# Chunked mixers: all chunk sums first, a state kept per chunk, outputs in one block, and mLSTM's gates in the SSD stage

### What does this kernel compute?

```python
# HGRN2, one chunk; SSD and mLSTM have the same form
o = (jnp.einsum('bhtk,bhkv->bhtv', qc * jnp.exp(b), s)
     + jnp.einsum('bhts,bhsv->bhtv', att, vc))
s = (jnp.exp(b[:, :, -1, :])[..., None] * s
     + jnp.einsum('bhsk,bhsv->bhkv', kc * jnp.exp(b[:, :, -1:, :] - b), vc))
# SSD: y = exp(cum) * (c @ h) + att @ x;  h = exp(cum[-1]) * h + (x * w_end) @ b   (h is 64 x 128 a head)
# mLSTM, besides its matrix cm: a normaliser nm and a running maximum
m = b + jnp.maximum(mm[..., None], lax.cummax(igc - b, axis=2))
w_in = jnp.exp(b + mm[..., None] - m)
nq = w_in * jnp.einsum('bhtk,bhk->bht', qc, nm) + jnp.sum(wts, axis=-1)
h = num / jnp.maximum(jnp.abs(nq), jnp.exp(-m))[..., None]
w_end = jnp.exp(b[..., -1:] - b + igc - m_end[..., None])
```

### Which lines change?

In HGRN2, SSD and mLSTM the chunk sums of all four chunks are computed first, each to its own columns of PSUM. VectorE then makes the four states one after another, each kept in a place of its own, with a copy in place of the step from a cleared state. The outputs of the chunks follow in one block; those of the first chunk have no product with a state. In SSD the three states are turned in one block, and the turned sample states, the sample sums and the last VectorE steps are put in another order. mLSTM's input weights, end weights and stabiliser (subtractions on VectorE, exponentials on ScalarE) stand in the SSD stage. The calls of `products` and `logits` are placed anew, and their number stays the same.

```diff
+        def chunk_state(c):
+
+            return Sp[:, c % 2, :, 64 * (c // 2 % 2):64 * (c // 2 % 2) + 64]
+
+        ssd_states = tt(3).rearrange("p q t -> p (q t)")[:, 0:512].rearrange("p (c q n) -> p c q n", c=2, q=2)
+
+        def ssd_state(c):
+
+            return ssd_states[:, c - 1] if c < 3 else Sp[:, c % 2, :, :]
+
+        def ssd_turned(c):
+
+            at = (8 * NT, 8 * NT + 256, 9 * NT)[c - 1]
+            return scr[:, at:at + 256].rearrange("p (q t) -> p q t", q=2)
+
...
-                    if 1 <= n <= 8:
+                    if 2 <= n <= 9:
                         products(1)
+                    if n in (1, 2, 3, 4, 5, 6, 7, 8, 10):
                         logits(1)
                     if n:
                         n, b, q = n - 1, (n - 1) // 2, (n - 1) % 2
...
-                pe.wait_ge(*hg_dve.at(l, "zero"))
-
-                def chunk(c, steps, dve, V_, A_, X_, K_):
-                    S = Sp[:, c % 2, :, 0:64]
+
+                def chunk_sums(steps, V_, K_):
+                    for c in range(NPB):
+                        for q in range(2):
+                            for i in range(2):
+                                last = mmul(Q1[LN[i], q, 66 * c:66 * c + 64], K_[LN[i], q, tk(c)], V_[LN[i], q, tk(c)], start=True, stop=True)
+                                if steps is ml_pe:
+                                    last = mmul(Q1[LN[i], q, 66 * c + 64:66 * c + 65], K_[LN[i], q, tk(c)], ONES[LN[i], 0:1],
+                                                start=True, stop=True)
+                        last.then_inc(*steps.did(l, f"k{c}"))
+
+                def chunk_out(c, dve, V_, A_, X_):
+                    S = chunk_state(c)
                     if c:
                         pe.wait_ge(*dve.at(l, f"s{c - 1}"))
                     for q in range(2):
                         for i in range(2):
-                            mmul(Q0[LN[i], q, tk(c)], V_[LN[i], q, tk(c)], A_[LN[i], q, tk(c)], start=True, stop=False)
-                        for i in range(2):
+                            last = mmul(Q0[LN[i], q, tk(c)], V_[LN[i], q, tk(c)], A_[LN[i], q, tk(c)], start=True, stop=(c == 0))
+                        for i in range(2 if c else 0):
                             last = mmul(Q0[LN[i], q, tk(c)], S[LN[i], q, :], X_[LN[i], q, tk(c)], start=False, stop=True)
-                    if steps is ml_pe:
-
+                    if dve is ml_dve:
                         for q in range(2):
                             for i in range(2):
-                                mmul(Q2[LN[i], q, tk(c)], ONES[LN[i], 0:64], A_[LN[i], q, tk(c)], start=True, stop=False)
-                            for i in range(2):
-                                last = mmul(Q2[LN[i], q, tk(c)], nst[LN[i], c % 2, q:q + 1].to_broadcast([64, 64]),
+                                last = mmul(Q2[LN[i], q, tk(c)], ONES[LN[i], 0:64], A_[LN[i], q, tk(c)], start=True, stop=(c == 0))
+                            for i in range(2 if c else 0):
+                                last = mmul(Q2[LN[i], q, tk(c)], nst[LN[i], c % 4, q:q + 1].to_broadcast([64, 64]),
                                             X_[LN[i], q, tk(c)], start=False, stop=True)
-                    last.then_inc(*steps.did(l, f"o{c}"))
-                    for q in range(2):
-                        for i in range(2):
-                            last = mmul(Q1[LN[i], q, 0:64], K_[LN[i], q, tk(c)], V_[LN[i], q, tk(c)], start=True, stop=True)
-                            if steps is ml_pe:
-                                last = mmul(Q1[LN[i], q, 64:65], K_[LN[i], q, tk(c)], ONES[LN[i], 0:1], start=True, stop=True)
-                    last.then_inc(*steps.did(l, f"k{c}"))
-
-                for c in range(NPB):
-                    chunk(c, hg_pe, hg_dve, VT, ATT, QEh, KWh)
-                sample_out(Q0, VT, ATT, sth, QEh).then_inc(*hg_pe.did(l, "os"))
+                    return last
+
+                chunk_sums(hg_pe, VT, KWh)
+                chunk_out(0, hg_dve, VT, ATT, QEh)
+                sample_out(Q0, VT, ATT, sth, QEh)
+                for c in range(1, NPB):
+                    last = chunk_out(c, hg_dve, VT, ATT, QEh)
+                last.then_inc(*hg_pe.did(l, "os"))
...
-                pe.wait_ge(*sd_dve.at(l, "xx"))
-                pe.wait_ge(*sd_dve.at(l, "zero"))
+                products(1)
+                logits(1)
+                for c in range(1, NPB):
+                    if c == 1:
+                        pe.wait_ge(*sd_dve.at(l, f"s{NPB - 1}"))
+                    for q in range(2):
+                        last = nc.tensor.transpose(Q2[:, q, 128 * c:128 * c + 128], ssd_state(c)[:, q, :], ID[:, :])
+                    last.then_inc(*sd_pe.did(l, f"t{c}"))
+                products(1)
+                logits(1)
                 for c in range(NPB):
-                    S = Sp[:, c % 2, :, :]
                     if c:
-                        pe.wait_ge(*sd_dve.at(l, f"s{c - 1}"))
+                        pe.wait_ge(*sd_act.at(l, f"t{c}"))
                     for q in range(2):
-                        last = nc.tensor.transpose(Q2[:, q, 0:128], S[:, q, :], ID[:, :])
-                    last.then_inc(*sd_pe.did(l, f"t{c}"))
-                    pe.wait_ge(*sd_act.at(l, f"t{c}"))
-                    for q in range(2):
-                        mmul(Q1[:, q, tk(c)], HT[:, q, :], C[:, 4 + q, tk(c)], start=True, stop=True)
+                        if c:
+                            mmul(Q1[:, q, tk(c)], ssd_turned(c)[:, q, :], C[:, 4 + q, tk(c)], start=True, stop=True)
                         for i in range(2):
                             last = mmul(Q0[LN[i], q, tk(c)], XT[LN[i], q, tk(c)], AT[LN[i], q, tk(c)], start=True, stop=True)
                     last.then_inc(*sd_pe.did(l, f"y{c}"))
-                    products(1)
-                    logits(1)
-                    for q in range(2):
-                        for i in range(2):
-                            last = mmul(Q2[LN[i], q, 128:256], XW[LN[i], q, tk(c)], BTK[LN[i], q, c, :], start=True, stop=True)
-                    last.then_inc(*sd_pe.did(l, f"k{c}"))
                 Q2f = Q2[:, :, :].rearrange("p a (b n) -> p (a b) n", n=128)
-                for q in range(2):
-                    pe.wait_ge(*sd_dve.at(l, "ss0" if q else f"s{NPB - 1}"))
+
+                def sample_turn(q):
                     for b in range(NB):
                         last = nc.tensor.transpose(Q2f[:, b, :], sts[:, q, b, :], ID[:, :])
                     last.then_inc(*sd_pe.did(l, f"t_{q}"))
-                    pe.wait_ge(*sd_act.at(l, f"t_{q}"))
+
+                def sample_y(q):
                     for b in range(NB):
                         cols = slice(SEQ + DS * b, SEQ + DS * (b + 1))
-                        last = mmul(Q1[:, q, cols], HTS[:, b, :], C[:, 4 + q, cols], start=True, stop=True)
+                        mmul(Q1[:, q, cols], turned_s[q][:, b, :], C[:, 4 + q, cols], start=True, stop=True)
                     for i in range(2):
                         last = mmul(Q0[LN[i], q, SEQ:T], XT[LN[i], q, SEQ:T], AT[LN[i], q, SEQ:T], start=True, stop=True)
                     last.then_inc(*sd_pe.did(l, f"y_{q}"))
-                    logits(1)
+
+                def sample_sums(q):
                     for b in range(NB):
                         for i in range(2):
                             last = mmul(Q2f[LN[i], b, :], XWX[LN[i], q, b, :], BTK[LN[i], q, NPB, :], start=True, stop=True)
                     last.then_inc(*sd_pe.did(l, f"k_{q}"))
+
+                sample_turn(0)
+                products(1)
+                logits(1)
+                pe.wait_ge(*sd_act.at(l, "t_0"))
+                sample_turn(1)
+                sample_y(0)
+                products(1)
+                logits(1)
+                pe.wait_ge(*sd_act.at(l, "t_1"))
+                pe.wait_ge(*sd_dve.at(l, "xx"))
+                sample_sums(0)
+                sample_y(1)
+                logits(1)
+                pe.wait_ge(*sd_dve.at(l, "ss0"))
+                sample_sums(1)
                 logits(1)
...
-                pe.wait_ge(*ml_dve.at(l, "kw0"))
+                pe.wait_ge(*ml_dve.at(l, "kw"))
                 pe.wait_ge(*ml_act.at(l, "vt"))
-                pe.wait_ge(*ml_dve.at(l, "zero"))
-                for c in range(NPB):
-                    chunk(c, ml_pe, ml_dve, VTm, WT, QW, KWm)
-                    products(1 if c else 2)
-                    logits(1)
+                chunk_sums(ml_pe, VTm, KWm)
+                chunk_out(0, ml_dve, VTm, WT, QW)
                 sample_out(Q0, VTm, WT, stm, QW)
                 for q in range(2):
                     for i in range(2):
@@ -941,19 +984,25 @@
                         for i in range(2):
                             last = mmul(Q2[LN[i], q, cols], stn[LN[i], q, b:b + 1].to_broadcast([64, 64]), QW[LN[i], q, cols],
                                         start=False, stop=(b == NB - 1))
```

(183 more changed lines are left out.)

44 lines of the change are left out of this document (16 added, 28 removed).

### What did one profiled run look like?

The page is one execution under the profiler, slowest core; times in us unless marked ns, Lnnn a source line. Parts: engine busy times, 40 slices in busy tenths (PEclk is TensorE's granted clock), DMA queues, the critical chain, the costliest instruction groups (busy, mean ns, idle before and its releaser), DMA issues.

```text
span 2409.4 us, 51415 instructions
## 1 busy us (share of the span) xinstructions
PE 2255.9 (94%) x23818; PEld 1529.5 (63%) x23818; DVE 574.8 (24%) x1240; ACT 411.0 (17%) x867; POOL 24.8 (1%) x48
## 2 busy tenths in 40 slices
PE   7998988899999999998988799999999999999987
PEld 5766665566776766766665566665566656666555
DVE  4443442341000024443442342001000010100103
ACT  3212420111000013212520212111111111110111
POOL 0000000000000000000000000000000000000000
PEclk9999988899999999998988899999999999999998
DMA  6221111143333333221112135698988989899850
GB/s 249 82 87 47 66 59 64 57 154 123 122 122 114 132 122 140 85 73 61 53 63 72 53 120 193 230 392 318 351 334 316 377 308 358 330 342 346 311 232 22
DMA packets 64557, 426.51 MB, mean 177 GB/s; under 512 B 7792, under 2 KB 10096, under 8 KB 20304
## 3 DMA queue, kind: packets, MB, share of 16 engines
q1 hardware_dynamic: 60224, 409.66, 45.3%
q0 software_dynamic: 3424, 12.76, 1.4%
q10 hardware_dynamic: 688, 0.72, 0.1%
HBM read 415.54 MB, written 7.58 MB: 176 GB/s over the span
## 4 chain that ended last, share of the span: by engine, by line
PE 90%; DVE 7%; ACT 2%; issue 1%; DMA 0%; DVEq 0%; ACTq 0%
PE PJ L530 31%; PE Q L1035 16%; PE Q L530 8%; PE Q L1063 5%; PE Q L1064 4%; PE Q L1036 3%; PE PJ L627 3%; PE Q L542 2%; PE Q L1081 2%; PE Q L1012 2%; PE Q L515 1%; PE Q L537 1%; PE PJ L1044 1%; PE Q L606 1%; PE Q L789 1%
## 5 line engine op out<-in xcount | busy, mean ns | idle before, releaser
L530 PE MATMUL PJ<-u,ring 128*128 128x320 f32 x2400 | 700.2, 448 | 19.6 <-DVE u L1595 15.9
L530 PEld LDWEIGHTS PJ<-u,ring 128*128 128x128 f32 x2400 | 468.9, 197 | 226.2 <-issue 44.3
L1035 PE MATMUL Q<-ring,mix 128*32 128x256 f32 (+1 forms) x4224 | 292.9, 361 | 0.9 <-ACT mix L1480 0.9
L1036 PE MATMUL Q<-mix 128*32 128x256 f32 (+1 forms) x1344 | 283.3, 363 | 0.0
L1035 PEld LDWEIGHTS Q<-ring,mix 128*32 128x32 f32 x4224 | 167.7, 110 | 80.6 <-DVE mix L2139 12.7
L1036 PE MATMUL Q<-ring,mix 128*32 128x256 f32 (+1 forms) x960 | 199.0, 362 | 0.0
L1035 PE MATMUL Q<-mix 128*32 128x256 f32 (+1 forms) x2688 | 190.5, 364 | 0.0
L2139 DVE TENSOR_TENSOR mix<-mix,Q 128x256 f32<-128x256 f32 (+1 forms) x72 | 28.7, 399 | 672.9 <-PE Q L1036 402.2
L1036 PEld LDWEIGHTS Q<-mix 128*32 128x32 f32 x1344 | 141.3, 109 | 11.1
L530 PE MATMUL Q<-u,ring 128*128 128x320 f32 x544 | 147.4, 432 | 0.0
L1035 PEld LDWEIGHTS Q<-mix 128*32 128x32 f32 x2688 | 104.4, 109 | 64.7 <-DVE mix L2139 8.3
(11 more groups left out here) (383 smaller groups left out, 2238.4 us busy)
## 6 DMA issues: line engine op xcount, KB each, us to landing
ring<-in_slabs_dram SPq DMA_DIRECT2D x123, 1024.0 KB, 4.8
ring<-in_xslabs_dram SPq DMA_DIRECT2D x110, 1024.0 KB, 7.1
mix<-in_xslabs_dram SPq DMA_DIRECT2D x106, 1024.0 KB, 7.6
ring<-in_xslabs_dram SPq DMA_DIRECT2D x38, 768.0 KB, 5.5
mix<-in_xslabs_dram SPq DMA_DIRECT2D x26, 768.0 KB, 5.9
sts<-in_st_ssd_dram POOLq DMA_DIRECT2D x2, 1024.0 KB, 8.8
out_ssd_s_dram<-sts POOLq DMA_DIRECT2D x2, 1024.0 KB, 4.1
cst<-in_cst_dram SPq DMA_DIRECT2D x1, 1678.0 KB, 14.8
```

The costliest lines, as they stand in the source:

```text
L530: last = mmul(out, w[:, k - k0, j * 128:(j + 1) * 128], rhs[:, k, :], start=(start and k == k0), stop=(stop and k == k1 - 1))
L1035: mmul(out[TW * t:TW * t + TW, :], xg[:, k, TW * t:TW * t + TW], wa[:, k, :], start=(k == 0), stop=(k == KT - 1))
L1036: last = mmul(out[3 * TW:, :], xg[:, k, TW * a:TW * a + TW], wb[:, k, :], start=(k == 0), stop=(k == KT - 1))
```

### How fast was the old version?

| what | value |
|---|---|
| median time of 3 runs | 2412.71 us (2406.49 to 2414.23) |
| time of the profiled execution, its span | 2411.27 us, 2409.4 us |
| mean granted clock of TensorE | 0.958 |
| TensorE busy | 2255.9 us, 94% |
| TensorE weight load busy | 1529.5 us, 63% |
| VectorE, ScalarE busy | 574.8 us (24%), 411.0 us (17%) |
| the chain that ended last | PE 90%, DVE 7%, ACT 2% |
| layer 0, 180 to 560 us: TensorE's waits in SSD for turned states (ACT copy, L883), and for the last state (L897) | 1.9 us in 4, 0.8 us in 1 |
| the same window: waits in HGRN2 and mLSTM chunks (L818) for states of L1851; for branch tiles (L627) | 2.2 us in 3; 1.4 us in 2 |
| the pair of SSD products with a turned state (L883) | 0.43 us |
| one logit tile (L530 x16) and one branch tile (L627 x4) at full clock | 4.47 us, 1.34 us |
| granted clock in 1190-1250, 1250-1310, 1310-1370 us (the same mixers in layer 1) | 0.86, 0.89, 0.81 |

### Did it help?

Faster: a run takes 1.7% less time than it did.

The changed kernel takes 2370.36 us (median of 3 runs, 2368.56 to 2373.59), against 2412.71 us before: a ratio of 0.9833, 95% interval 0.9801 to 0.9865. It is faster by 42 us, inside the range of the prediction and 17 us above its centre.

A forecast was written before the change was run, and what follows sets the result against it. The prediction took TensorE as the bound; 2412.7 us less 43 for waits and zero products (about 21.7 per layer) and 16 for the clock gave about 2353 us, between 2328 and 2384.

The forecast's parts named there:

- That TensorE's work, waits and clock set the time: Whole kernel: TensorE, busy 94% of the span, is the bound, so only its work, waits and granted clock move the time.
- The waits of SSD, 12.4 us, all taken off: SSD stage, one layer: branch products and logits fill all TensorE waits for states, turns and the norm, saving 12.4 us.
- HGRN2, 4.7 us: HGRN2 stage, per layer: 2.5 us before the last attention block and 2.2 us between chunks go.
- mLSTM: 2.3 us of the 6.8, and 1.4 us for branch tiles: mLSTM stage, per layer: 2.3 of 6.8 us waiting for gates and weights, most of 1.4 for products; 3.6 us go.
- The clock, 8 us per layer: Per layer, a 0.84 clock loses 19 us of full-speed work; 8 us return where waits go, 16 in all.
- The way to the other side: Small-product blocks lower the clock longer; new waits for VectorE's longer row return the gain and 10 us: 2422 us; slower 0.04.

### Why was the prediction right, and where its sum was off?

**The main cause.** The change made the kernel faster by 42 us because SSD's states no longer stand between its products. With the order of SSD alone put back, the kernel took 2417 us against some 2368 on that chip, so this part is worth about 48 us, more than the whole gain. Part of it is waits that went away: SSD's 12.4 us of waits per layer became 2.2. Nearly as much again is the clock that those waits had brought down: with the order put back the stage took 23.6 us more in layer 0, and its waits 15.3 us where they had been 2.2, which leaves 10.5 us for slower products. The rest of the change nearly cancels out: by marks in the traces of before and after, layer 0 gains some 12 us in the HGRN2 stage and 22 in SSD, and loses 13.7 in mLSTM. The kernel before with its waits filled by products that nobody reads, the order of the real work unchanged, took 2369.6 us against 2408.4: 39 us faster by the clock alone. The two ways to the same time do not add up, since both gain from the same stretches.

**That TensorE's work, waits and clock set the time.** Right. Up to the start of mLSTM in layer 0 the kernel after is 34.8 us ahead with equal tiles done. The waits named for HGRN2 and SSD sum to 18.5 us before and 3.8 after (0.8 + 0.8 in HGRN2; 0.36 + 0.68 + 1.15 in SSD), so 14.7 us are waits and about 20 are the clock and the few dropped products.

**The waits of SSD, 12.4 us, all taken off.** Nearly right: 1.15 us before the norm, 0.68 for a branch tile and 0.36 for weights remain.

**HGRN2, 4.7 us.** Right for the waits: 6.1 us of them became 1.6. The stage gained some 12 us in all; the clock of 300 to 360 us went from 0.86 to 1.00.

**mLSTM: 2.3 us of the 6.8, and 1.4 us for branch tiles.** The first was right: the wait became 4.5 us, and with the gates put back it was 6.3, so 1.8 us of the 2.3 are the gates. The kernel's time rose with them from about 2368 to 2372.6, but the intervals of the two overlap. The second was wrong: branch tiles wait for VectorE 5 times in the window instead of twice, 3.4 us instead of 1.4.

**The step that failed** is one that the prediction took for granted: that the new places of logit and branch tiles cost nothing. The prediction asked what fills each wait, and not what each tile needs. Weights are loaded into a ring of 5 places, and the new order puts a logit pair right behind the branch pair whose end frees the place for its weights. So TensorE waits 4.86 and 4.81 us for the ring in layer 0, and as long in layer 1: 9.7 us per layer that the sum did not have. With one pair of branch tiles moved ahead of the logit pair, all waits for the ring fell from 10.0 to 1.1 us in the layer and the kernel to 2348.3 us, about 20 us less than the kernel after on that chip; by the ratio to before that is 2351 us where the prediction had 2353. Had the transfers been slow, the move would have left the time where it was.

**The clock, 8 us per layer.** Right in kind, wrong in size and place. It was about 20 us up to mLSTM, dropped products included, more than twice as much. In the mLSTM stage it was a loss: the stage takes 13.7 us more than before with the same tiles. Its waits sum to 19.8 us there where they were 11.3 (6.80, 0.68, 0.68, 1.25, 1.85), 8.6 more, and the other 5 us are the clock. So the sum had 21.7 us for work and waits and 8 for the clock per layer; measured are 14.7 less 8.6, that is 6.1, for waits, and about 15 for the clock and the dropped products. That the total came within 17 us of the forecast is in part luck: the waits gave less than a third of what was counted, and the clock nearly twice.

**The way to the other side,** in which blocks of small products hold the clock down, is real but small. With mLSTM's wait filled in the kernel after, the time fell by 9 us to 2360.6, and yet the clock dropped some 5 us into the block of 64x64 and 64x8 products, with no wait in it. The same fall, with no wait near it, shows in the kernel before with its waits filled (a product group of 1.05 us took 1.61, the branch tile behind it 2.50 instead of 1.34) and behind SSD's block in the kernel after. How much of the low clock in mLSTM is the block, and how much the waits of 0.7 us around the branch tiles behind it, was not taken apart. The other half of that rival, new waits for VectorE's longer row, showed only as the 2 us for branch tiles.

The Trainium skill (TensorE: Matmul & The Clock Gate, the section "A second HAM failure mode: psum-queue depth-cycling") tells of a kernel whose TensorE idles briefly but often between groups of matmuls, so that its clock keeps changing between the two levels. The trace agrees: the clock of 360 to 420 us is 0.84 with waits of 0.5 to 2.7 us and 1.00 with the same waits filled. The fall inside a block of small products, with no pause in it, is a second matter and rests on the runs of this case alone.

### What carries over to other kernels?

Where the granted clock is below 1.00 around short waits, price such a wait at more than its length: here 39 us came back from filling about 20 us of waits in each of two layers, without shortening one of them. When filler work is moved into waits, follow its own inputs too, above all which place in a ring its weights need and which other tile frees that place; keep one full load (about 4.8 us here) of other work between the two. Compare stages at marks where the same work is done, since a gain of 35 us and a loss of 14 in one layer look like one middling gain in the total. A block of small products is no safe place for the clock either, though it has no waits: in three of the blocks looked at it fell.

### What did the runs show of the hardware?

- Extra work can make a kernel faster: 162 unread 128x128x128 products, about 0.24 us each, took the time from 2408.4 to 2369.6 us, with the clock in 360 to 420 us going from 0.84 to 1.00.
- Waits as short as 0.5 to 0.8 us, two of them in about 11 us and small products between, were enough to bring the clock to its lower level of 1.2 GHz (branch tiles of 2.50 us in place of 1.34), in the kernel before and again when SSD's order was put back. With the waits of these stages filled, the same branch tiles took 1.34 us.
- A stretch of 64-column and 8-column products, with one wait of 0.45 us at its start, ended at the lower clock after about 5 us of it. The same came once with the last wait 30 us back, and once behind 3.5 us of 64-column products; like blocks at two other places kept the full clock.
- A load of 1 MB of weights into the ring kept TensorE waiting 4.8 us when nothing stood between the release and the use.
